# A two-layer decoder trunk with a hierarchical mixture of experts: the router taken tile by tile, and its tables split

## The chip, the core and the metric

One core of a Trainium2 chip runs the whole kernel in one launch. The metric is the device time of that launch in microseconds (us); lower is better.

## What is computed

The input x has 512 rows of 1024 elements, float32; `mem` has 256 rows. Two layers follow one another. Each mixes the tokens (layer 0 by pooling and spatial gating, layer 1 by a gated short convolution), attends with 4 heads to `mem`, and then sends every token to 2 of 32 experts. After each of the three parts x becomes LayerNorm(ALPHA * x + part). The part that the change touches is the last:

```python
logits_g = x32 @ wr_g + br_g                      # 4 groups
g_sel = argmax(logits_g);  gate_g = softmax(logits_g)[g_sel]
logits_e = (x32 @ wr_e[g_sel]) + br_e[g_sel]      # 8 experts of the group
top_v, top_i = lax.top_k(logits_e, 2)
gates = gate_g * softmax(top_v)
# tokens sorted by expert, padded to blocks; per block of expert e:
hid = silu(xblk @ w1[e]) * (xblk @ w3[e])         # 1024 -> 512
y[token] += gate * (hid @ w2[e])                  # 512 -> 1024
```

## The kernel before

**Engines.** Each engine has its own program; semaphores order them. SP issues all weight loads. PE (TensorE) does the products, ACT (ScalarE) drains banks and rounds the high parts, DVE (VectorE) forms the low parts, the norms and the router, POOL (GpSimd) the small loads and the gathers.

**Banks and ring.** `schedule()` (L63) names every product, a job, and gives it one of eight banks of PSUM, in turn (`job`, L73) or by hand (`job_at`, L69). A job waits until the bank's job before it is drained. `place_tiles()` (L222) gives each 2 MB weight tile a slot: the six of the ring, area_x and area_kv. SP issues the tiles strictly in the stream's order, each after its slot's release. In the expert loops the slots follow `SLOT_ORDER` (L49): seven in layer 0, eight in layer 1.

**Products outside the experts** are made from three passes (high by high, high by low, low by high) at L698. `split_weights` forms high parts on ACT (L1133) and low parts on DVE (L1374).

**Router.** `layer_norm` (L1377) makes x in four tiles of 128 rows; at the wo product tiles 0 and 1 are turned (L740) and routed (L914) before the last rows are multiplied (`ROUTE_AT`, L59), and DVE takes their logits between the norms of tiles 2 and 3 (L1760). `router` on DVE (L1563) then works on all four tiles at once: best group, first and second expert (`first_of`, L1548, four operations each), the mask `chosen`. PE's `rank` (L918) counts, with `before` and `ones` as stationary operands, how many rows ahead chose each expert. DVE computes from the ranks each assignment's block (an expert's first block holds 64 rows, further ones overflow into 16 more) and its row there, builds `at_slot` and `at_block`, and PE's `slot_table` (L929) turns these into the token of each slot. DVE writes `from_row`; POOL gathers the rows by it from a copy of x in HBM (`gather`, L1826). DVE then prepares the overflow blocks and the gates, and `gate_table` (L938) follows behind pair 0's first product. POOL's order (L1814, L1881): the powers of the norm, gb for the next norm, four stores of x rows (L1817) once all of x is ready, an iota, the wait for `rows_known`; in layer 0 then the router weights and biases of layer 1 (L1805 to L1811), and the gathers.

**Expert loop.** 16 pairs of experts per layer, six weight tiles each: w1 and w3 of the one, w1 and w3 of the other, the two w2. PE's order for a pair p (L1017): first hidden product (`hidden`, L969, 16 matmuls of 64 columns for each of its two tiles), the first four products of pair p - 1 back to tokens (L1014, L1015), second hidden product, turn, transposes of pair p + 1's rows, further products back, and the output product (`expert_out`, L992, drawn at L1001). A tile's slot is released when its whole product is filled. DVE multiplies the hidden halves (L1676) and adds to x (L1696); at p = 0 `take_gates` (L1660) stands between the two hidden multiplications.

**Keys and values of layer 1** depend on `mem` only. In layer 0 two key tiles are loaded ahead of the first loop and multiplied in four pieces (`key_piece`, L787) between the steps of the router; the value tile 0 is multiplied in the loop ahead of and behind the first product of pair 6 (`V_PAIR`); the value tile 1 in two pieces after the loop (L1095, L1097), with the transposes of tile 0 between them. Their banks:

```python
for m in range(MT):
    job_at((turn[0] + 2 * TT - MT) % BANKS, "v", 1, 1, m)
    xt_jobs(3 * l + 3, ((0,), (1, 2, 3))[m])
```

`xt_jobs` moves `turn` by two in the first round, so that piece 1 has the bank of the transposes of tile 0, which is drained by DVE's `low_xt` (L1361), behind the split of the next weights (L1765).

## Time and profile before

| | |
|---|---|
| median of 3 runs | 1751.1 us (1750.83 to 1751.11) |
| profiled execution, own time | 1751.14 us |
| its span, first to last instruction | 1749.0 us |
| mean granted TensorE clock | 0.963 |
| PE busy with matmuls | 1588.2 us, 91% |
| DVE / ACT / POOL busy | 686.9 / 340.6 / 88.2 us |
| moved by DMA | 490.45 MB, mean 280 GB/s |

The shares are averages over stages of different kinds. The span runs: layer 0's mixer and attention to about 324, its router to 380, its expert loop to 855; then the same for layer 1, with its router from 1219 to 1255 and its loop to 1722; the rest is the last norm. An engine's idle time is put down to what ended it ("<-"). The chain is followed back from the last instruction. A granted clock of 1.00 is 2.4 GHz, 0.50 is 1.2 GHz. Matmuls of float32 appear as two passes each (x32 for 16).

### The profile page before, as it was taken

The numbers are of one execution on the slowest core, as the hardware profiler recorded it, in microseconds if no ns is written. First come the engines' busy times: TensorE is split into PE (matmuls) and PEld (weight loads), VectorE is DVE, ScalarE is ACT, GpSimd is POOL, SyncE is SP. The second block draws the span as 40 slices with busy tenths as digits, with TensorE's granted clock in tenths as the row PEclk, the third lists the DMA queues.
The fourth block names the chain that finished last, engine by engine and source line by source line (L and its number), as shares of the span: only waits on it lengthen the run. The fifth ranks groups of instructions, "written<-read, shape, count | busy, mean of one in ns | idle before, by whom it ended". The sixth has DMA issues, their size and how long they took to land.

```text
span 1749.0 us, 17711 instructions
## 1 busy us (share of the span) xinstructions
PE 1588.2 (91%) x7312; PEld 944.9 (54%) x7312; DVE 686.9 (39%) x1065; ACT 340.6 (19%) x530; POOL 88.2 (5%) x118
## 2 busy tenths in 40 slices
PE   7999999979999999899879998999599998999994
PEld 5879877854434434343358877867333443343432
DVE  4666344422332323223544267145423332233336
ACT  3224341111111111111121222240011111111110
POOL 3000000110000000000000001001000000000000
PEclk9999999889999999999999999999599999999997
DMA  8324411759999999999632222115599999999992
GB/s 281 113 73 169 145 49 49 284 164 426 426 427 422 425 425 428 426 427 427 270 120 97 96 96 74 47 74 205 213 415 427 426 427 426 427 426 427 427 426 84
DMA packets 67761, 490.45 MB, mean 280 GB/s; under 512 B 6992, under 2 KB 7072, under 8 KB 43104
## 3 DMA queue, kind: packets, MB, share of 16 engines
q1 hardware_dynamic: 59248, 468.73, 65.4%
q0 software_dynamic: 8432, 20.55, 3.4%
q8 instruction: 62, 1.02, 0.2%
q14 instruction: 19, 0.16, 0.0%
HBM read 491.35 MB, written 6.29 MB: 285 GB/s over the span
## 4 chain that ended last, share of the span: by engine, by line
PE 65%; DMA 27%; DVE 5%; issue 2%; ACT 1%; SPq 1%; POOL 0%; DVEq 0%; POOLq 0%
PE ps L698 29%; DMA ring<-in_w_dram 21%; PE ps L977 17%; PE ps L1001 6%; DMA area_x<-in_w_dram 4%; PE ps L859 2%; PE ps L882 2%; PE ps L740 2%; PE ps L1014 1%; PE ps L793 1%; PE ps L1015 1%; PE ps L960 1%; DVE xs L1394 1%; PE ps L801 1%; DVE stats L1340 1%
## 5 line engine op out<-in xcount | busy, mean ns | idle before, releaser
L977 PE MATMUL ps<-ring,area_b 128*64 128x512 f32 x1648 | 462.5, 604 | 40.0 <-DMA ring<-in_w_dram 27.5
L977 PEld LDWEIGHTS ps<-ring,area_b 128*64 128x64 f32 x1648 | 152.4, 139 | 263.6 <-issue 261.4
L1676 DVE TENSOR_TENSOR area_a<-area_a,ps 64x512 f32<-64x512 f32 x64 | 69.3, 1082 | 456.9 <-ACT area_a L1241 456.9
L1001 PE MATMUL ps<-ring,area_a 128*64 128x512 f32 x816 | 228.2, 599 | 1.0 <-ACT area_a L1245 0.6
L1374 DVE TENSOR_TENSOR w_lo<-ring,w_hi 128x2048 fp32r<-128x2048 f32 x50 | 112.4, 2288 | 119.7 <-ACT w_hi L1133 119.6
L1696 DVE TENSOR_TENSOR xs<-xs,ps 128x512 f32<-128x512 f32 x240 | 151.1, 682 | 20.2 <-PE ps L1015 18.5
L1241 ACT ACTIVATE area_a<-ps 64x512 f32<-64x512 f32 x64 | 37.9, 592 | 534.5 <-PE ps L977 534.5
L1001 PEld LDWEIGHTS ps<-ring,area_a 128*64 128x64 f32 x816 | 70.5, 138 | 110.3 <-issue 109.6
L1683 DVE SCALAR_TENSOR_TENSOR y_lo<-ps,gate_of,y_hi 128x512 fp32r<-128x512 f32 x64 | 48.0, 750 | 205.0 <-ACT y_hi L1250 205.0
L977 PE MATMUL ps<-area_x,area_b 128*64 128x512 f32 x272 | 121.8, 601 | 4.6 <-DMA ring<-in_w_dram 4.6
L1133 ACT ACTIVATE w_hi<-ring 128x2048 fp32r<-128x2048 f32 x50 | 93.1, 1913 | 115.2 <-PE ps L698 107.4
L1014 PE MATMUL ps<-y_hi,selector 128*128 128x512 f32 x256 | 110.5, 432 | 2.3 <-DVE xs L1696 2.2
L1015 PE MATMUL ps<-y_lo,selector 128*128 128x512 f32 x256 | 100.7, 393 | 0.0
L698 PE MATMUL ps<-x_hi,w_hi 128*128 128x512 f32 x384 | 96.8, 395 | 2.9 <-issue 2.9
L698 PE MATMUL ps<-x_hi,w_lo 128*128 128x512 f32 x384 | 95.1, 390 | 0.0
L698 PE MATMUL ps<-x_lo,w_hi 128*128 128x512 f32 x384 | 94.9, 389 | 0.0
L1250 ACT ACTIVATE y_hi<-ps,gate_of 128x512 fp32r<-128x512 f32 x64 | 44.0, 687 | 224.8 <-PE ps L1001 224.8
L698 PEld LDWEIGHTS ps<-x_hi,w_hi 128*128 128x128 f32 x384 | 72.9, 191 | 18.9 <-issue 3.7
L698 PEld LDWEIGHTS ps<-x_hi,w_lo 128*128 128x128 f32 x384 | 72.4, 189 | 15.2
L698 PEld LDWEIGHTS ps<-x_lo,w_hi 128*128 128x128 f32 x384 | 72.1, 188 | 15.0
L1828 POOL DMA_INDIRECT area_b<-x_rows,from_row x32 | 31.9, 997 | 764.9 <-PE ps L960 718.9
L1014 PEld LDWEIGHTS ps<-y_hi,selector 128*128 128x128 f32 x256 | 48.1, 188 | 38.9 <-issue 29.3
(211 smaller groups left out, 1793.4 us busy)
## 6 DMA issues: line engine op xcount, KB each, us to landing
ring<-in_w_dram SPq DMA_DIRECT2D x154, 2048.0 KB, 23.5
area_x<-in_w_dram SPq DMA_DIRECT2D x26, 2048.0 KB, 25.1
area_kv<-in_w_dram SPq DMA_DIRECT2D x12, 2048.0 KB, 25.9
ring<-in_w_in_odd_dram SPq DMA_DIRECT2D x6, 2048.0 KB, 8.1
ring<-in_wk_x_dram SPq DMA_DIRECT2D x4, 2048.0 KB, 7.8
ring<-in_wv_x_dram SPq DMA_DIRECT2D x4, 2048.0 KB, 8.1
ring<-in_wq_x_dram SPq DMA_DIRECT2D x4, 2048.0 KB, 7.8
ring<-in_wo_x_dram SPq DMA_DIRECT2D x4, 2048.0 KB, 8.1
```

Of the source, the lines that this page charges most:

```text
L698: mm = pe.matmul(dst, stationary, moving, start=(n == 0 and k == 0), stop=(n == 2 and k == KD - 1))
L977: mm = pe.matmul(dst[half * SLOTS:(half + 1) * SLOTS, :], xgt[:, k, b * SLOTS:(b + 1) * SLOTS], w[half][:, k * HID:(k + 1) * HID], start=( ...
L1001: mm = pe.matmul(dst[b * SLOTS:(b + 1) * SLOTS, :], hidt[b][:, q, :], w[b][:, q * D + h * HALF:q * D + (h + 1) * HALF], start=(q == 0), st ...
L1014: pe.matmul(dst, stationary, y_hi[:, h, :], start=True, stop=False)
L1015: pe.matmul(dst, stationary, y_lo[:, h, :], start=False, stop=True).then_inc(*at_.fills("C", p, n))
L1133: act.activation(w_hi[number % 2][:, ks, :], tile_view(slot, KD)[:, ks, :], ACT.Copy).then_inc(w_hi_set, 1)
L1241: act.activation(silu_sb, ps[0:SLOTS, H_BANKS[b], :], ACT.Silu).then_inc(at_.silu_done, 1)
L1250: act.activation(y_hi[:, h, :], ps[:, Y_BANKS[h], :], ACT.Copy, scale=gate_column(at_, p)).then_inc(at_.y_hi_set, 1)
L1374: dve.tensor_tensor(w_lo[number % 2][:, ks, :], tile_view(slot, KD)[:, ks, :], w_hi[number % 2][:, ks, :].bitcast(F32), ALU.subtract).then ...
L1676: dve.tensor_tensor(hid[b].rearrange("s (q p) -> s p q", q=4), silu_sb.rearrange("s (p q) -> s p q", q=4), ps[SLOTS:P, H_BANKS[b], :].rear ...
L1683: dve.scalar_tensor_tensor(out=y_lo[:, h, :], in0=ps[:, Y_BANKS[h], :], scalar=gate_column(at_, p), in1=y_hi[:, h, :].bitcast(F32), op0=AL ...
L1696: add = dve.tensor_tensor(acc, acc, ps[:, CHUNK_BANKS[n], :], ALU.add)
```

## The change

The router's choice is made tile by tile (`choose`), tiles 0 and 1 between two norms, tile 2 before tile 3's logits, with two operations for each "first of the best" where there were four. PE adds the first three tiles into the ranks before the fourth mask is known. The row in an expert's first block is taken straight from the rank, and the token table covers first blocks only, in half columns (twice as many matmuls, 64 columns each). Overflow blocks and gates are worked out after that, and their tables are built behind pair 0's second hidden product and its first turn.

Further: x rows are stored as each tile is ready, ahead of the load of gb; the loads of layer 1's router weights move to pair 5 of the loop. Of layer 1's two key tiles one is multiplied in four quarters between the router's steps, and the other goes into the loop of layer 0 at pair 3; the value tile moves from pair 6 to pair 8. Slot 0 comes first in layer 0's order, and slot 1 is free after the last quarter. In the first and last pair of each layer a tile holds the first (or second) half of both matrices, in two 1 MB loads, products start with the first of them and release it at half (`mid_filled`). The banks of value tile 1's two pieces are counted from one fixed base. The core of the diff:

```diff
+SLOT_ORDER = ((0, 4, 5, 2, 3, AREA_X, 1), (1, 0, AREA_KV, 4, 5, 2, 3, AREA_X))
...
+LOOP_TILES = {3: "k", 8: "v"}
+LOOP_TILE = {"k": 1, "v": 0}
+V_SLOT, ROUTER_PAIR = 2, 5
+HALVED = (0, PAIRS - 1)
+MID_FILLS = 3
...
-            k_job(1, 1, 0)
         job("table", l)
-        if l == 0:
-            k_job(1, 1, 1)
+        quarter(2)
+        quarter(3)
         for p in range(PAIRS):
...
             stream.append(("kept", ("v", 1, 1), ("v", 1, 1, MT - 1)))
+            tail_bank = turn[0] + 2 * TT - MT
             for m in range(MT):
-                job_at((turn[0] + 2 * TT - MT) % BANKS, "v", 1, 1, m)
+                job_at((tail_bank + m) % BANKS, "v", 1, 1, m)
...
+            landed[slot] += 32 if p in HALVED else 16
+            if p in HALVED and j % 2 == 0:
+                release[slot] = ("mid", MID_FILLS * (len(HALVED) * l + HALVED.index(p)) + j // 2 + 1)
+            else:
+                release[slot] = ("filled", (("H", l, p, 0), ("H", l, p, 1), ("Y", l, p, 1))[j // 2])
         elif kind in ("turn", "kept"):
...
+                for n, (w, e, k) in enumerate((((w1, a, 8), (w3, a, 8)), ((w1, b, 8), (w3, b, 8)),
+                                               ((w2, a, 4), (w2, b, 4)))[j // 2]):
+                    rows_of = w[l, bass.ds(e, 1)].rearrange("o (p k) n -> p (o k n)", k=k)
+                    sp.dma_start(place_[:, n * 2048:(n + 1) * 2048],
+                                 rows_of[:, j % 2 * 2048:(j % 2 + 1) * 2048]).then_inc(signal, 16)
...
             def rank(l):
                 dst, done = begin("rank", l)
+                pe.wait_ge(chosen_ready, TT * l + 3)
+                one = lambda t: chosen[:, t * EXPERTS:(t + 1) * EXPERTS]
+                pe.matmul(dst[:, 0:3 * EXPERTS], before[:, :], chosen[:, 0:3 * EXPERTS], start=True, stop=False)
+                pe.matmul(dst[:, EXPERTS:3 * EXPERTS], ones[:, :], chosen[:, 0:2 * EXPERTS], start=False, stop=False)
+                pe.matmul(dst[:, 2 * EXPERTS:3 * EXPERTS], ones[:, :], one(0), start=False, stop=False)
+                last, total = (dst[:, n * EXPERTS:(n + 1) * EXPERTS] for n in (3, 4))
+                for t in range(3):
+                    for whole in (last, total):
+                        pe.matmul(whole, ones[:, :], one(t), start=False, stop=False)
+                pe.wait_ge(chosen_ready, TT * l + 4)
+                pe.matmul(last, before[:, :], one(3), start=False, stop=False)
+                pe.matmul(total, ones[:, :], one(3), start=False, stop=True).then_inc(done, 1)
+            def by_block(dst, slots, values):
+                for n in range(2 * TT):
+                    t, c = n // 2, n % 2
+                    for h in range(2):
+                        mm = pe.matmul(dst[h * SLOTS:(h + 1) * SLOTS, :], slots[:, t, c, :], values(t, c, h),
+                                       start=(n == 0), stop=(n == 2 * TT - 1))
+                return mm
             def slot_table(l):
                 pe.wait_ge(place_ready, l + 1)
                 dst, done = begin("table", l)
+                by_block(dst[:, 0:PAIRS], at_slot, lambda t, c, h: at_num[:, t, c, h:EXPERTS:2]).then_inc(done, 1)
             def gate_table(l):
                 pe.wait_ge(gates_placed, l + 1)
                 dst, done = begin("gate_table", l)
+                by_block(dst[:, 0:PAIRS], at_slot, lambda t, c, h: at_gate[:, t, c, h:EXPERTS:2])
+                pe.wait_ge(more_placed, l + 1)
+                by_block(dst[:, PAIRS:PAIRS + MORE], at_more_slot,
+                         lambda t, c, h: at_more_in[:, t, c, :, h * MORE // 2:(h + 1) * MORE // 2]).then_inc(done, 1)
...
+                if at_.ahead or p not in HALVED:
+                    at_.wait_drained(pe, "X", p, 1)
                 dst = take(at_, "H", p, b)
+                if not at_.ahead and p in HALVED:
+                    for k in range(KD):
+                        if k % 4 == 0:
+                            at_.wait_drained(pe, "X", p, k // 4)
+                            w = tile_of(2 * b + k // 4)
+                        for half in range(2):
+                            mm = pe.matmul(dst[half * SLOTS:(half + 1) * SLOTS, :], xgt[:, k, b * SLOTS:(b + 1) * SLOTS],
+                                           w[:, half * 2048 + k % 4 * HID:half * 2048 + (k % 4 + 1) * HID],
+                                           start=(k == 0), stop=(k == KD - 1))
+                        if k == 3:
+                            mm.then_inc(mid_filled, 1)
+                    mm.then_inc(*at_.fills("H", p, b))
+                    return
...
+                    for part in range(2):
+                        w = tile_of(4 + part)
+                        for h in range(2):
+                            for q in range(2):
+                                for b in range(2):
+                                    at_col = b * 2048 + q * D + h * HALF
+                                    mm = pe.matmul(dsts[h][b * SLOTS:(b + 1) * SLOTS, :], hidt[b][:, 2 * part + q, :],
+                                                   w[:, at_col:at_col + HALF],
+                                                   start=(part == 0 and q == 0), stop=(part == 1 and q == 1))
+                            if part:
+                                mm.then_inc(*at_.fills("Y", p, h))
+                        if part == 0:
+                            mm.then_inc(mid_filled, 1)
+                    return
...
+                        loop_piece(extra, 0)
                     hidden(at_, p, 0, tile_of)
-                    if l == 0 and p == V_PAIR:
-                        value_piece(1, 0, 1)
-                    if p == 0:
-                        gate_table(l)
-                    else:
+                    if extra:
+                        loop_piece(extra, 1)
+                    if p:
                         back_to_tokens(at_, p - 1, range(4))
                     hidden(at_, p, 1, tile_of)
                     hidden_turned(at_, p, 0)
+                    if p == 0:
+                        gate_table(l)
                     if p + 1 < PAIRS:
...
                 transpose_x(3 * l + 2, [2])
                 route(l, 2)
+                quarter(0)
                 transpose_x(3 * l + 2, [3])
                 route(l, 3)
+                quarter(1)
                 rank(l)
                 slot_table(l)
+                quarter(2)
+                quarter(3)
...
+            def first_of(out, values, top, best):
+                weight = weight_e[:, 0:values.shape[1]]
+                link(dve.scalar_tensor_tensor(out=out, in0=values, scalar=top, in1=weight, op0=ALU.is_equal, op1=ALU.mult))
+                link(dve.tensor_reduce(best, out, AX.X, ALU.max))
+            def choose(l, t):
+                one = lambda v: v[:, t:t + 1]
+                lg = logits[:, t, 0:GROUPS]
+                link(dve.tensor_reduce(one(gmax), lg, AX.X, ALU.max))
+                first_of(w_g, lg, one(gmax), one(mg))
+                link(dve.tensor_scalar(w_g, w_g, one(mg), -BIG, ALU.not_equal, ALU.mult))
+                link(dve.tensor_tensor(lm.rearrange("p (g e) -> p g e", g=GROUPS),
+                                       logits[:, t, GROUPS:].rearrange("p (g e) -> p g e", g=GROUPS),
+                                       w_g.unsqueeze(2).broadcast_to([P, GROUPS, PER_GROUP]), ALU.add))
+                link(dve.tensor_reduce(one(v0), lm, AX.X, ALU.max))
+                first_of(w_e, lm, one(v0), one(m0))
+                link(dve.tensor_scalar(oh[:, t, 0, :], w_e, one(m0), None, ALU.is_equal))
+                link(dve.scalar_tensor_tensor(out=lm, in0=oh[:, t, 0, :], scalar=-3 * BIG, in1=lm, op0=ALU.mult, op1=ALU.add))
+                link(dve.tensor_reduce(one(v1), lm, AX.X, ALU.max))
+                first_of(w_e, lm, one(v1), one(m1))
+                dve.scalar_tensor_tensor(out=chosen[:, t * EXPERTS:(t + 1) * EXPERTS], in0=w_e, scalar=one(m1),
+                                         in1=oh[:, t, 0, :], op0=ALU.is_equal, op1=ALU.add).then_inc(chosen_ready, 1)
+                link(dve.tensor_scalar(oh[:, t, 1, :], w_e, one(m1), None, ALU.is_equal))
             def take_logits(l, ts):
...
+            def route_first(l):
+                take_logits(l, ROUTE_FIRST)
+                for t in ROUTE_FIRST:
+                    wait_drained(dve, "route", l, t)
+                    choose(l, t)
...
+                take_logits(l, [2])
+                wait_drained(dve, "route", l, 2)
+                choose(l, 2)
+                dve.memset(xg[0], 0.0).then_inc(xg_cleared, 1)
+                take_logits(l, [3])
+                wait_drained(dve, "route", l, 3)
+                choose(l, 3)
+                all_ = [P, TT, 2, EXPERTS]
+                link(dve.tensor_tensor(at_num.rearrange("p t c e -> p t (c e)"), oh.rearrange("p t c e -> p t (c e)"),
+                                       number_t[:, :].unsqueeze(2).broadcast_to([P, TT, 2 * EXPERTS]), ALU.mult))
+                wait_filled(dve, "rank", l)
+                ranks = bank("rank", l)[:, 0:TT * EXPERTS].rearrange("p (t e) -> p t e", t=TT)
+                link(dve.tensor_tensor(prod, oh, ranks.unsqueeze(2).broadcast_to(all_), ALU.mult))
+                link(dve.tensor_reduce(pos, prod, AX.X, ALU.add))
+                slots = [P, 2 * TT, SLOTS]
+                wide = lambda v: v.rearrange("p t c s -> p (t c) s")
+                each = lambda v, n: v.rearrange("p t c -> p (t c)").unsqueeze(2).broadcast_to([P, 2 * TT, n])
+                dve.tensor_tensor(wide(at_slot), each(pos, SLOTS), iota_s[:, :].unsqueeze(1).broadcast_to(slots), ALU.is_equal)\
+                   .then_inc(place_ready, 1)
+                dve.memset(xg[1], 0.0).then_inc(xg_cleared, 1)
+                wait_filled(dve, "table", l)
+                dve.tensor_scalar(from_row[:, 0:PAIRS], bank("table", l)[:, 0:PAIRS], float(INVALID), None, ALU.add)\
+                   .then_inc(rows_known, 1)
+                dve.wait_ge(rows_known, l + 1)
+                dve.tensor_copy(token_of[:, 0:PAIRS], from_row[:, 0:PAIRS]).then_inc(*is_drained("table", l))
+                link(dve.tensor_tensor(exp_g, logits[:, :, 0:GROUPS], gmax.unsqueeze(2).broadcast_to([P, TT, GROUPS]), ALU.subtract))
                 dve.tensor_tensor(dexp, v1, v0, ALU.subtract).then_inc(gate_in_ready, 1)
                 for n in range(2):
                     link(dve.memset(scan[n][:, 0:EXPERTS // 2], 0.0))
...
+                link(dve.tensor_tensor(prod, oh, slot.unsqueeze(2).broadcast_to(all_), ALU.mult))
+                link(dve.tensor_reduce(place_n, prod, AX.X, ALU.add))
+                link(dve.tensor_copy(place[:, :], place_n.rearrange("p t c -> p (t c)")))
                 link(dve.tensor_scalar(place_lo[:, :], place[:, :], SLOTS - 1, None, ALU.bitwise_and))
...
+                    part = slice(h * MORE // 2, (h + 1) * MORE // 2)
...
+                dve.tensor_tensor(at_gate, oh, gates[:, :, :].unsqueeze(3).broadcast_to(all_), ALU.mult).then_inc(gates_placed, 1)
+                dve.tensor_tensor(at_more_in[:, :, :, 1, :], at_more, gates[:, :, :].unsqueeze(3).broadcast_to([P, TT, 2, MORE]),
+                                  ALU.mult).then_inc(more_placed, 1)
...
-                link(dve.tensor_copy(gate_of[SLOTS:P, :], bank("gate_table", l)[SLOTS:P, 1:BLOCKS:2]))
+                table = bank("gate_table", l)
+                dve.tensor_copy(gate_of[:, 0:PAIRS], table[:, 0:PAIRS])
+                dve.tensor_copy(gate_of[:, PAIRS:], table[:, PAIRS + MORE // 2:PAIRS + MORE])
+                link(dve.tensor_scalar(from_row[:, PAIRS:], table[:, PAIRS:PAIRS + MORE // 2], float(INVALID), None, ALU.add))
+                link(dve.tensor_copy(token_of[:, PAIRS:], from_row[:, PAIRS:]))
...
-                           between=lambda t: take_logits(l, ROUTE_FIRST) if t == 3 else None)
+                           between=lambda t: route_first(l) if t == 3 else None)
                 router(l)
...
-                for t in range(TT):
-                    pool.dma_start(x_dram[l][t * P:(t + 1) * P, :], xs[:, t, :]).then_inc(x_stored, 16)
+                load_gb(3 * l + 2)
                 pool.iota(iota_t, [[1, S]], base=0, channel_multiplier=0, allow_small_or_imprecise_dtypes=True)\
                     .then_inc(iota_ready, 1)
...
+                    if p == ROUTER_PAIR and l + 1 < DEPTH:
+                        load_router(l + 1)
+                        load_biases(l + 1)
...
-                powers(TT)
-                load_gb(3 * l + 2)
+                for t in range(TT):
+                    powers(1)
+                    pool.wait_ge(x_ready, TT * (3 * l + 1) + t + 1)
+                    pool.dma_start(x_dram[l][t * P:(t + 1) * P, :], xs[:, t, :]).then_inc(x_stored, 16)
                 dispatch(l)
```

Not shown: the new names and areas of the small tables, ACT's drains in the same new order, layer 1's waits for four key jobs, and the constants `number_t` (token number) and `weight_e` (32 less the index).

## Rows read from the trace of the kernel before

**Rows 1.** The page's slices of the span: GB/s in 40 equal parts.
```profile
GB/s 281 113 73 169 145 49 49 284 164 426 426 427 422 425 425 428 426 427 427 270 120 97 96 96 74 47 74 205 213 415 427 426 427 426 427 426 427 427 426 84
```

**Rows 2.** Chain of waits, router and loop of layer 0: start us, us.
```profile
328.86 1.97 PE ps L740 x8
...
344.69 13.90 PE ps L793 x64
...
367.12 9.26 DMA area_b<-x_rows,from_row
...
380.09 9.89 PE ps L977 x32
389.98 1.92 PE ps L943 x16
...
402.36 7.09 PE ps L1001 x32
...
429.35 7.02 PE ps L1001 x32
```

**Rows 3.** DMA issues at 351, 825, 1680; all stores: us to landing.
```profile
ring<-in_w_dram SPq DMA_DIRECT2D x1, 2048.0 KB, 7.8
...
ring<-in_w_dram SPq DMA_DIRECT2D x1, 2048.0 KB, 20.9
...
area_x<-in_w_dram SPq DMA_DIRECT2D x1, 2048.0 KB, 31.4
...
x_rows<-xs POOLq DMA_DIRECT2D x8, 512.0 KB, 21.1
```

**Rows 4.** Timeline of SP's queue: the last tile issued in each expert loop.
```profile
826.54 0.33 SPq L620 DMA_DIRECT2D ring<-in_w_dram  x1
...
1682.49 0.43 SPq L620 DMA_DIRECT2D area_x<-in_w_dram  x1
```

**Rows 5.** Chain of waits, router and first product of layer 1.
```profile
1222.15 3.61 PE ps L914 x16
...
1242.49 3.67 PE ps L934 x16
1247.66 4.08 DMA area_b<-x_rows,from_row
...
1255.43 9.13 PE ps L977 x32
```

**Rows 6.** Timeline, layer 0, before the last norm tile: idle before in brackets.
```profile
318.21 0.69 DVE L1423 SCALAR_TENSOR_TENSOR work<-xs,ps 128x512 f32<-128x512 f32 x1 [6.81 <-PE ps L698]
...
325.27 1.95 PE L914 MATMUL ps<-wr,area_x 128*128 128x36 f32 x16 [0.78 <-ACT area_x L1104]
```

**Rows 7.** Busy time by stretch, each engine; then granted clock.
```profile
336.00:338.00 2.00, 2.00 (x6) 1.64 (x5) 1.76 (x8) 0.00 (x0) 0.00 (x0) 0.50 1.04 428
338.00:340.00 2.00, 2.00 (x11) 1.72 (x11) 1.77 (x7) 0.00 (x0) 0.00 (x0) 1.00 0.96 406
```

**Rows 8.** Timeline of DVE, router of layer 1, two operations.
```profile
1235.23 0.18 DVE L1601 TENSOR_SCALAR work<-work 128x32 f32<-128x32 int32 x1
...
1240.02 1.29 DVE L1621 TENSOR_TENSOR area_a<-place,iota_s 128x512 f32<-128x512 int32 x2
```

**Rows 9.** The page's groups: weight loads of 64 and of 128 columns.
```profile
L977 PEld LDWEIGHTS ps<-ring,area_b 128*64 128x64 f32 x1648 | 152.4, 139 | 263.6 <-issue 261.4
...
L698 PEld LDWEIGHTS ps<-x_hi,w_hi 128*128 128x128 f32 x384 | 72.9, 191 | 18.9 <-issue 3.7
```

**Rows 10.** Chain of waits, end of the loop of layer 0.
```profile
837.79 7.10 PE ps L977 x32
...
848.25 7.04 PE ps L1001 x32
...
896.85 130.84 PE ps L698 x576
```

**Rows 11.** Timeline of PE: the second value piece after the loop.
```profile
884.63 8.55 PE L801 MATMUL ps<-ring,area_e 128*128 128x512 f32 x16 [8.64 <-DVE x_lo L1359]
```

222 lines of the change are left out of this document (89 added, 133 removed).

## The prediction

> **What bounds the kernel now.** The profiled execution took 1751.14 us, its span is 1749.0 us; the median of the runs shown is 1751.1, so sums made against the one hold for the other. I read the slices first: in two long stretches the DMA engines move 422 to 428 GB/s [rows 1], slice after slice. These are the two expert loops, and there the stream of weight tiles (2 MB each) is the limit. The chain of waits agrees: late in both loops it runs through landings of weight tiles. So the end of a loop is fixed by three things: when the full ring is first released, how many tiles follow, and what is left to do when the last one lands. In layer 0 the first product of pair 0 ends at 389.98 [rows 2] and releases two tiles; a tile issued into an empty queue lands after 7.8 us [rows 3], so 397.8. The last one, 89 tiles on, is issued at 826.54 [rows 4] and lands 20.9 later [rows 3], at 847.4: 5.05 us a tile, gathers included. In layer 1: release 1264.56 [rows 5], first landing 1272.4, last at 1682.49 + 31.4 = 1713.9 [rows 3, 4], 87 tiles on: 5.07 each. What runs before a loop is worth its time once for once, if it moves the release that gates the stream; after the last landing everything counts.
>
> **Before the loop, layer 0.** Route 2 ends at 327.2 [rows 6]. The first key quarter (16 passes; 64 take 13.90 [rows 2], so 0.217 each) holds PE to 330.7, past 328.86 where tile 3's transposes began [rows 2]. Tile 3's transposes, copy and product took 1.97 + 0.73 + 3.61 = 6.3 at the lower clock [rows 2, 5]; at the upper one PE's parts halve (route 2's product took 1.95 [rows 6]), 3.5. The granted clock is 0.50 at 336 and 1.00 at 338, after PE had been idle in pieces and then busy [rows 7] (the levels are 1.2 and 2.4 GHz). The quarter fills one of those holes but may itself run slow: product 3 ends between 334.2 and 340.5; I take 336.0.
> DVE then takes 14 linked operations to the last chosen mask, on one tile, where it took 19 on four. One of 32 elements is 0.18 and 0.21 with its link [rows 8]: 3.2 with the logits, 339.2. The choices of tiles 0 and 1 (2 x 15 x 0.21 = 6.3) lie in DVE's 6.81 us wait for tile 3's residual [rows 6]; without that cover they would delay tile 3, which has slack of some 4 us more on its second half. Rank is 22 passes at 0.12 (16 took 1.92 [rows 2]) behind the second quarter (339.5): 342.1. The place then takes three operations, two of 256 elements (between 0.18 and 0.65 [rows 8], 0.43) and one of 512 (0.65): 1.7, so 343.8, where 27 operations stood. The table has 32 passes of 64 columns where there were 16 of 128; the trace has none so small. Bounds: half a pass (0.06) and a whole one (0.12); I take 0.085, scaled as the weight loads of 64 and 128 columns stand, 139 to 191 ns [rows 9]: 2.7, 346.5. DVE 0.25, POOL 0.85 (as 1246.8 to 1247.66): the gather is issued at 347.6 and lands 4.1 later if alone [rows 5]. Before, seven router and bias loads stood ahead of it on POOL, and it took 9.26 beside a tile [rows 2]. Now PE is the later one: quarters 3 and 4 hold it to 353.5. Transposes and copies (3.7 at the lower clock) 3.0, plus 2.5 for a clock that drops over rank and table (0 to 7): the first product starts at 359.0 instead of 380.09 [rows 2].
> The Trainium skill ("TensorE: Matmul & The Clock Gate", LDWEIGHTS) prices a weight load by its columns, 64 at half of 128; by that the table would be 1.9 us and the gate tables below 3.9. "TensorEngine Tiling (Array Packing)", Instruction Overhead, warns against tiling a dimension that is already small; by it the passes keep their price and the two would be 3.8 and 7.7. The nearest row (0.12, 128 columns) shows neither.
>
> **Pair 0.** Gate tables now are 64 passes behind turn 0, and DVE must read them before it multiplies hidden 1: 5.4 for the passes (3.8 to 7.7), then 3.9 of copies, product and turn. The old 1.9 gap between the products goes [rows 2]. Length: 7.1 + 7.0 + 9.3 + 7.1 = 30.5 (it was 29.4). DVE's overflow chain (some 40 operations, 12.5 us by their sizes) runs from 346.8 to 359.5, hidden under the first product, which ends at 366. Even with PE free at the gather's landing that product would end at 362; past that point the chain would cost us for us.
>
> **The key tile in the loop** is the one thing that is paid back. Pairs take 26.9 while PE leads (402.36 to 429.35 [rows 2]). Pair 0 ends at 389.5, pair 2 at 443.3; piece, product, piece (21.1) release the key tile's slot at 464.4. SP issues in order, so the tile that goes there holds up all behind it: it lands at 472.2, and 72 follow at 5.05: 835.8, against 847.4. That is 11.6 of the 21.1 gained: one more tile in the saturated stream, and the hole. The value tile at pair 8: pair 3 ends at 484.3, pair 7 at 591.9, the slot is free at 613.0 and can be landed in by 620.8, while the stream comes to it at 472.2 + 31 x 5.05 = 628.8. With 8 us in hand it costs nothing. The mid releases of pair 0 save the wait of one half product, but this is gated later and counts as nothing here. Last pair in halves: when a tile of hidden 1 lands, half a product remains, 3.5 instead of 7.1 [rows 10]; the second product starts 3.5 earlier (844.7) and its second half at 848.2, just behind the landing at 847.4. **Layer 0: 11.6 + 3.5 = 15.1.**
>
> **Between the layers.** PE stood 8.64 us before the second value piece, until DVE's low copy of tile 0 drained its bank [rows 11]; that copy waits behind the weight split on DVE. With banks numbered from a fixed base, piece 1 takes the next bank, free since the loop. It starts at 876.0 and takes 7.0 instead of 8.55, since PE doesn't stop; transposes follow at 883 instead of 893, tile 3 being ready at 879.4, and the first product comes at 886.8 for 896.85 [rows 10]. w_lo is there at 883.9. Next late would be ACT's high copies. From there PE is dense for 130.84 us [rows 10], so it all counts. **10.0** (bounds 0 and 10).
>
> **Layer 1.** Product 3 still ends at 1225.8 [rows 5]. Chosen 1228.9; but PE has 18 early rank passes at 0.22 behind product 3: 1229.8, four more, 1230.7; place 1232.4. Table at the lower clock: 16 took 3.67 [rows 5], 32 at 0.72 of it 5.3 (3.7 to 7.3): 1237.7. Gather issued 1238.8 instead of 1247.66. Weights and store moved at full rate until about 1243 before; 1.5 MB of the stores now go early, 3.5 us less, so the gather overlaps little: 5.1. First product 1247.6 (1255.43). With no extra tile in this loop, the first slot that pair 0's output product gives back gates the stream: 9.1 + 7.0 + 9.3 + 3.5 = 28.9, 1276.5; landing 1284.3, 83 more at 5.07: 1705.1 against 1713.9. 8.8, tail 3.5, less 1 for a slower second product (0 to 3). **11.3.**
> Queues: POOL issues a row store (0.53) between two powers, whose inputs come 2 us later; gb goes behind the last. SP issues six more DMAs in a halved pair at 0.4, far from its limit.
>
> **Sum:** 15.1 + 10.0 + 11.3 = 36.4; 1751.1 - 36.4 = **1714.7 us**, chance 0.50.
>
> **Rivals.**
> A. Between the layers another wait ends last (ACT's copies, the bank's older use), and nothing is gained there: 1725. For it: four engines meet there. Against: the idle is put down to one release. 0.15.
> B. The gather waits for the last row store. Stores landed 21.1 us after issue beside the burst [rows 3]: 329.4 + 21.1 = 350.5 and 1219.5 + 21.1 = 1240.6; plus gathers of 9.26 as in layer 0. Layer 0 loses 4, layer 1 about 4: 1722. Against: six transfers shared that time, now three. 0.12. "DMA: Bandwidth & Descriptors" of the Trainium skill (Queues, rings) has engines take turns between queues by packets, which speaks against the full 21.
> C. PE keeps the upper clock through rank, table and pair 0, narrow passes at half price: 4 + 2 in layer 0, 4 in layer 1: 1705. 0.13.
> D. The lower clock is granted from 336 to the first product and again in pair 0 of both layers, and the value tile stalls too: 10 + 3 + 3 + 4: 1735. 0.07.
> E. Slower: 1 MB halves expose their fixed part. A tile alone lands in 7.8, in the queue in 5.05, so 2.8 is covered by what is in flight. If none of it were for the 24 extra transfers, 67 us: 1782; it decides above 36.4 of 67, 54% exposed. Against: queued tiles land back to back in every loop row. 0.03. "DMA: Bandwidth & Descriptors" of the Trainium skill (Bandwidth) has 1 MB reach 341 GB/s where 16 MB reaches 425; by that figure the 24 halved tiles would lose 1.2 each, 29 us, an estimate for transfers that are alone.
>
> **Numbers.** Range 1703 to 1730: C's end and most of A and B inside, D and E out, the bounds of table, gates and clock added partly. A measurement here can tell 0.2% (3.5 us). Faster 0.95, within 0.01 (D with more), slower 0.04 (E, or the loop of layer 0 bound by PE to its end).
>
> **What would show it.** First product at 359 and, 25 us earlier than above, 1222.5 (the PE line of `hidden`), with the gather landed before PE is free in layer 0; a DMA hole of a few us near 455 to 465; last landings near 836 and 1680; no idle before the second value piece; the second half of the last output product right behind the landing; 24 more weight issues. The sum is wrong if DMA slices show under 420 GB/s elsewhere in the loops, if `hidden` of pair 1 waits for a tile, if the granted clock is 0.50 in the router of layer 0 for more than 10 us, or if DVE's overflow chain ends after the first product.

## The result, and the profile after

The changed kernel takes **1701.0 us** (median of 4 runs, 1699.1 to 1701.6), the kernel before beside it 1751.0; the ratio is 0.9718, 95% interval 0.9701 to 0.9735. The profiled execution took 1700.75 us, its span is 1698.5 against 1749.0: 50.5 less, where the prediction had 36.4. The result lies 2 us below the range, and 13.7 below the forecast.

By the three places of the prediction: the output product that ends layer 0's loop ends at 833.33 instead of 855.29, 22.0 (foretold 15.1); the first product of layer 1 stands at 862.97 instead of 896.85 [rows 10], another 11.9 (10.0); the mixer and attention of layer 1 give 0.4 back; layer 1 takes 17.1 off (11.3). Each place gave more than foretold, the two routers with their pair 0 most of all.

Layer 0, the chain of waits of the changed kernel (start us, us, what), to hold against [rows 2]:

```profile
327.66 5.22 PE ps L834 x16
...
334.54 1.95 PE ps L957 x16
336.49 3.53 PE ps L834 x16
...
340.61 1.34 PE ps L972 x12
...
342.50 0.43 DVE work L1692
...
344.16 1.11 PE ps L982 x32
345.27 8.79 PE ps L834 x32
...
355.89 13.88 PE ps L1035 x64
370.17 1.98 PE ps L982 x64
...
375.20 7.09 PE ps L1072 x32
```

L834 are the key quarters, L957 the route of tile 3, L972 part of the rank, L1692 the first operation of the place, L982 the tables, L1035 both hidden products of pair 0, L1072 its output product. Up to the place the steps come when they were foretold: route 3 ends at 336.49 (336.0), rank is done before 342.5 (342.1), the table starts at 344.16 (343.8). Then the first surprise: the table's 32 passes take 1.11 us, **0.035 each where 0.085 was taken**, and the gate tables' 64 take 1.98, 0.031 each. These are the passes' shares of a whole stretch. Before, 128-column passes had cost 0.12; the rank's twelve here, 128 columns too, cost 0.11.

The key tile's hole, busy time by stretch (PE, PEld, DVE, ACT, POOL, then granted clock, share of DMA, GB/s):

```profile
440.00:445.00 5.00, 5.00 (x25) 3.20 (x25) 0.00 (x0) 0.60 (x1) 0.00 (x0) 1.00 1.00 282
445.00:450.00 5.00, 5.00 (x26) 1.47 (x22) 0.00 (x0) 0.00 (x0) 0.00 (x0) 1.00 1.00 371
...
455.00:460.00 5.00, 5.00 (x23) 3.56 (x23) 2.09 (x4) 0.60 (x1) 0.00 (x0) 1.00 0.57 170
```

The hole of 455 to 460 is the wait for the key tile's slot (DMA share 0.57). The dip at 440 to 450 has share 1.00: the engines are taken, but move less. There the small loads of layer 1's router run. Both are measured below, the first by moving the tile and the second by moving the loads.

Between the layers, the timeline of the changed kernel:

```profile
857.82 4.49 DVE L1464 TENSOR_TENSOR w_lo<-ring,w_hi 128x2048 fp32r<-128x2048 f32 x2
...
862.23 4.87 DVE L1449 TENSOR_TENSOR x_lo<-ps,x_hi 128x512 fp32r<-128x512 f32 x8
862.97 3.78 PE L731 MATMUL ps<-x_hi,w_hi 128*128 128x512 f32 x8 [4.04 <-DVE x_lo L1449]
```

The second value piece no longer waits for its bank (it starts at 847.59; the 8.64 of [rows 11] are gone). But half of that wait has moved on: the first product of layer 1 waits 4.04 us for the same low copy of tile 0, whose bank it takes over, and that copy still stands behind the weight split.

Layer 1, chain of waits, to hold against [rows 5]:

```profile
1198.74 1.92 PE ps L982 x32
...
1201.69 6.04 DMA area_b<-x_rows,from_row
...
1210.70 16.38 PE ps L1035 x64
...
1227.47 1.98 PE ps L982 x64
...
1232.50 8.78 PE ps L1072 x32
```

At a granted clock of 0.50 the table takes 1.92 (0.060 a pass; 5.3 us were foretold), at 1.00 the gate tables take 1.98 again. The gather takes 6.04, not 5.1: weight tiles still moved beside it to 1206. Then both loops run as before at 421 to 428 GB/s, but for the slice with the two dips (365), as the page's slices of the changed kernel show ([rows 1] before):

```profile
GB/s 273 134 75 161 162 50 58 217 374 421 365 428 425 421 427 426 426 428 424 335 124 99 100 99 91 34 71 236 312 400 427 426 426 426 428 426 428 427 423 118
```

### The profile page after: what moved, and what is told of

Same layout as the page of the kernel before. It is cut to its first block, busy times and chain, and to the rows that moved or that the text cites. A ratio compares the mean times of both kernels' runs of the same rounds, so it can differ in the third digit from the quotient of the medians.

```text
span 1698.5 us, 18141 instructions
## 1 busy us (share of the span) xinstructions
PE 1580.7 (93%) x7464; PEld 938.9 (55%) x7464; DVE 702.3 (41%) x1151; ACT 341.0 (20%) x532; POOL 89.0 (5%) x119
## 4 chain that ended last, share of the span: by engine, by line
PE 71%; DMA 21%; DVE 4%; issue 2%; ACT 1%; SPq 1%; DVEq 0%; POOLq 0%
PE ps L731 30%; PE ps L1045 16%; DMA ring<-in_w_dram 15%; PE ps L1085 6%; DMA area_x<-in_w_dram 5%; PE ps L1035 3%; PE ps L1098 2%; PE ps L1072 2%; PE ps L1099 2%; PE ps L902 2%; PE ps L925 2%; PE ps L773 1%; PE ps L1014 1%; PE ps L834 1%; DVE xs L1484 1%
## 5 line engine op out<-in xcount | busy, mean ns | idle before, releaser
L1045 PE MATMUL ps<-ring,area_b 128*64 128x512 f32 x1424 | 401.0, 598 | 27.2 <-DMA ring<-in_w_dram 18.1
L1045 PEld LDWEIGHTS ps<-ring,area_b 128*64 128x64 f32 x1424 | 130.1, 138 | 223.0 <-issue 223.0
L1085 PE MATMUL ps<-ring,area_a 128*64 128x512 f32 x736 | 198.4, 595 | 0.0
L1085 PEld LDWEIGHTS ps<-ring,area_a 128*64 128x64 f32 x736 | 60.9, 137 | 95.9 <-issue 95.9
```

The costliest lines, as they stand in the source:

```text
L1045: mm = pe.matmul(dst[half * SLOTS:(half + 1) * SLOTS, :], xgt[:, k, b * SLOTS:(b + 1) * SLOTS], w[half][:, k * HID:(k + 1) * HID], start=( ...
L1085: mm = pe.matmul(dst[b * SLOTS:(b + 1) * SLOTS, :], hidt[b][:, q, :], w[b][:, q * D + h * HALF:q * D + (h + 1) * HALF], start=(q == 0), st ...
```

## The experiments

Each is one edit of the changed kernel, the last one two; times are medians of 4 runs, each beside the kernel before. Profiled executions differ by up to 4.6 us in where the route of tile 3 starts (330.6 to 335.2), so small effects are read from a stretch's length and not from its position. One length of each layer serves throughout, from pair 1's first hidden product to the end of the last output product. In layer 0 it is 451.2 us in the changed kernel and 450.7 to 451.6 in the seven experiments that leave the loop's tiles and halves as they are (450.8 in the middle of the eight); in layer 1 430.1, and 429.6 to 432.0 in ten (430.4). Each comes from one profiled execution per kernel, so a difference inside these spreads, 0.9 and 2.4, shows nothing.

**The price of a narrow pass, taken twice.** The loop of `by_block`:

```diff
-                for n in range(2 * TT):
+                for n in 2 * tuple(range(2 * TT)):
```

> Every pass of the gather's table and of the gate tables is made twice (32 more and 64 more in each layer), into the same places. Theory (such a narrow pass costs 0.031 to 0.035 at the upper clock and 0.060 at the lower): 1.1 and 2.0 more in layer 0, 1.9 and 2.0 more in layer 1, all of it on the path, 7.0 in all: 1708. Rival, the price that the prediction took (0.085 each at the upper clock): 2.7, 5.4, 5.3 and 5.4 more, 18.8: 1720. A third: the passes are covered by something else on the path (a copy, the link to DVE), and the time stays within 3 of 1701.

1709.6 us, ratio 0.977 (0.9744 to 0.9796): 8.6 more. Chain of waits, layer 0:

```profile
345.02 2.42 PE ps L982 x64
...
371.89 3.85 PE ps L982 x128
379.32 9.40 PE ps L1072 x32
```

32 more passes cost 1.31, 64 more cost 1.87; in layer 1 they cost 1.70 and 1.87. That is 6.75, 0.03 a pass at the upper clock and 0.04 to 0.05 where it was the lower one for a part or the whole. What goes beyond it is in part the clock: layer 0's output product behind the doubled tables takes 9.40 instead of 7.09. The rival price (18.8) is out, and the passes do lie on the path.

**Why so little.** The same passes, lower column half first and then the upper:

```diff
-                for n in range(2 * TT):
-                    t, c = n // 2, n % 2
-                    for h in range(2):
+                for h in range(2):
+                    for n in range(2 * TT):
+                        t, c = n // 2, n % 2
```

> The passes of both tables in another order: all of the lower column half first, then all of the upper, where the changed kernel alternates between the halves from pass to pass; their number and sizes stay. Theory A (the low price of 0.031 to 0.035 comes from two passes in different column halves running beside each other): apart each costs about twice as much, 0.06 to 0.07, the table of layer 0 takes 2.2 for 1.11, the gate tables 4.0 for 1.98, and the time is near 1708. Theory B (a pass of 64 columns on a few moving rows simply costs that little, whichever half follows): table and gate tables keep 1.1 and 2.0, and the time stays within 2 of 1701.

1707.9 us, ratio 0.9769 (0.9742 to 0.9797): 6.8 more, with not a pass added. Chain of waits, layer 0:

```profile
343.89 2.33 PE ps L982 x32
...
372.22 3.22 PE ps L982 x64
379.23 8.72 PE ps L1072 x32
```

The table doubles (2.33 for 1.11; the granted clock fell to 0.50 in its second half), layer 1's goes from 1.92 to 3.21, the gate tables from 1.98 to 3.22. Why not from 1.98 to twice that shows when the gate tables' passes are counted alone. Each line below counts the passes (first x) that have begun since shortly before the first one, up to a later and later time, all at a granted clock of 1.00. This kernel, halves apart:

```profile
372.10:372.50 0.40, 0.35 (x6) 0.35 (x7) 1.00 1.05 451
372.10:372.86 0.76, 0.71 (x12) 0.71 (x13) 1.00 0.95 410
372.10:373.06 0.96, 0.91 (x19) 0.91 (x20) 1.00 0.95 410
372.10:373.42 1.32, 1.27 (x25) 1.27 (x26) 1.00 1.01 434
```

The changed kernel, and the kernel before with its passes of 128 columns:

```profile
370.05:370.50 0.45, 0.40 (x14) 0.40 (x15) 1.00 0.93 400
370.05:370.90 0.85, 0.80 (x28) 0.80 (x28) 1.00 0.99 424
```

```profile
389.85:390.50 0.65, 0.59 (x5) 0.59 (x6) 1.00 0.00 0
389.85:391.50 1.65, 1.59 (x14) 1.59 (x15) 1.00 0.70 119
```

While one half's passes follow one another, 6 begin in 0.36 us, 0.06 each: half of the 0.11 of a 128-column pass (9 in 1.00). Around 372.96, where the lower half's passes end and the upper's begin, 7 begin in 0.20, 0.03 each, the rate of the alternating kernel (14 in 0.40). After that it is 6 in 0.36 again. So theory A holds, and its price of 0.06 for a pass alone; its 4.0 for the gate tables came out at 3.22 because the order still changes halves at three places. The order also changes something else: alternating neighbours take the same stationary operand, and those of one half do not. That isn't what makes them cheap, since at 372.96 the neighbours' operands differ as well. And the 0.06 goes with the stationary columns, as far as the rows reach: the rank's 128-column passes with 32 moving columns cost 0.11, as those with 52 did before; here it is 16 to 20. "TensorEngine Tiling (Array Packing)" of the Trainium skill (Key Properties) says that different tiles of the array can load and multiply in parallel; these runs agree, 0.03 against 0.06 a pass. The Instruction Overhead section of the same page, as the prediction read it, would have had a pass keep its price; the trace speaks against that here, since even passes of one half cost 0.06 for 0.11.

**The gather's place free of the overflow chain.** DVE's operations from `scan` to `more` (9.0 us here) moved ahead of the place:

```diff
                 wait_filled(dve, "rank", l)
+                ... scan, slots, overflow places and blocks
                 dve.tensor_tensor(prod, oh, ranks..., ALU.mult)
                 link(dve.tensor_reduce(pos, prod, AX.X, ALU.add))
```

> DVE builds the whole overflow chain (scan, slots, blocks: 8.7 us of linked operations) before the place, as the kernel before did in effect; the place itself is still taken from the rank, and all else stays. Theory (the gather's place free of that chain is the core of the router's gain): the table comes 8.7 later in both layers; layer 0 had 0.6 us between the gather's landing and PE's end with the key quarters, so some 7 to 8.7 of it reach the first product; layer 1 takes all 8.7 (PE waits for the gather there): 16 to 18 more, 1717 to 1719. Rival 1 (the chain's operations overlap something I don't see, or the gather is late for another reason): under 8 more in all, below 1709. Rival 2 (a later gather also meets weight tiles, as the 9.26 of the kernel before did): 20 to 26 more, 1721 to 1727.

1719.2 us, ratio 0.9821 (0.9805 to 0.9838): 18.2 more. Chain of waits, both layers:

```profile
354.88 1.89 PE ps L982 x32
...
1219.80 1.92 PE ps L982 x32
1222.75 4.06 DMA area_b<-x_rows,from_row
```

From the start of route 3 to the table it is 20.26 instead of 11.30, in layer 1 19.04 instead of 10.09. (In layer 0 this length is 9.62 where the key quarter ahead of route 3 ran at the lower clock, as in the changed kernel, and 11.30 where the one behind it did, as here.) In layer 1 two of the nine come back: with the stream's tiles all landed, the gather takes 4.06 instead of 6.04. Of the parts tried alone this is the largest, and neither rival holds.

**Gate tables beside the first product.** `gate_table` called ahead of pair 0's transposes:

```diff
                 at_ = main[l]
+                gate_table(l)
                 gathered_rows(at_, 0, 0)
```

> PE makes the gate tables ahead of the first transposes of pair 0 instead of behind hidden 1's first half of work; nothing else moves. Theory (they stand beside the first product because DVE's chain ends only when that product starts): PE waits for DVE until about 357 in layer 0 and 1212 in layer 1, then 2.0 of passes and 2 to 3 of transposes, so the first products start some 5 and 6 later, and 2.0 each comes back behind them: 6 to 8 more, 1707 to 1709. Rival (the work is the same and PE had slack either way): within 2 of 1701.

1710.8 us, ratio 0.9782 (0.9766 to 0.9799): 9.8 more. Timeline of PE, both layers:

```profile
354.19 2.05 PE L982 MATMUL ps<-area_a 128*64 128x16 f32 x64 [2.42 <-DVE area_a L1762]
...
1213.69 3.61 PE L982 MATMUL ps<-area_a 128*64 128x16 f32 x64 [11.14 <-DVE area_a L1762]
```

PE waits for DVE as expected. The time is 2 us over the expectation, and the clock can account for it: both hidden products of layer 0 take 16.48 for 13.88. In layer 1 it nearly cancels, as the tables take 3.61 at the lower level and the output product 7.09 where the changed kernel's takes 8.78.

**The router loads of layer 1** issued on POOL ahead of the gathers, as before (the two calls `load_router(l + 1)`, `load_biases(l + 1)` moved back in front of the gathers).

> The router's weights and biases of the next layer are again issued on POOL ahead of the gathers (seven issues in layer 0), as before the change. Theory (the move of these loads is what lets the gather of layer 0 be issued at 346.4, but PE is busy with the last two key quarters to 354, so only what goes beyond that cover counts): the gather is issued 3 to 6 later and lands 3 to 5 later, of which 0 to 3 reach the first product: 1701 to 1704. Rival (the gather is late by all of it and by contention with the loads): 1705 to 1707.

1702.6 us, ratio 0.9737 (0.9718 to 0.9755). The gather is issued at 349.25, 6.3 behind the end of the table instead of 1.1, and PE waits 1.35 for it. The first product comes 22.84 behind the start of route 3, against 21.28 in the changed kernel at the same clock. So 1.6 of the 5.2 reach it; as the prediction had it, the key quarters hide the most of these issues. The time itself, 1.5 more, is no difference that four runs from 1698.2 to 1706.7 can tell. The stretches of the loop:

```profile
440.00:445.00 5.00, 5.00 (x24) 2.58 (x24) 0.00 (x0) 0.60 (x1) 0.00 (x0) 1.00 1.02 433
...
450.00:455.00 5.00, 5.00 (x25) 4.39 (x24) 0.84 (x1) 0.00 (x0) 0.00 (x0) 1.00 0.32 138
455.00:460.00 5.00, 5.00 (x24) 3.02 (x24) 2.48 (x4) 0.60 (x1) 0.00 (x0) 1.00 0.55 154
```

Without the loads there is no dip at 440 (433 GB/s for 282), but the stream then comes sooner to the key tile's slot and waits longer for it. The loop takes 450.7 as elsewhere: ahead of this hole the dip costs its end nothing that shows.

**The key tile in the loop.** `LOOP_TILES = {6: "v"}`, the second key tile and its two pieces back ahead of the loop, and the value tile and the order of the slots with it (slot 0 last):

> The key tile of pair 3 goes back ahead of layer 0's loop (both its pieces of 7 us behind the four quarters), with its slot; one tile fewer in the loop, no hole at 440 to 460. Theory (the key tile in the loop is paid back nearly whole: one tile of 5.05 in the stream and a hole of some 7): the first product of layer 0 starts some 14 later than 355.9, near 370; the last landing of layer 0 comes 14 less 12, about 2 later; 1703. Rival 1 (the hole costs nothing, since the stream catches up): only the 5.05 come back, 1710. Rival 2 (the hole is larger than the trace shows): within 1 of 1701 or below it.

1706.6 us, ratio 0.976 (0.9743 to 0.9776): 5.6 more. Chain of waits, the first product:

```profile
367.63 13.88 PE ps L1039 x64
```

From route 3 to the first product 35.15 instead of 21.28, 13.9 more; the loop from pair 1 on 443.6 for 450.8, 7.2 less. So of the 13.9 that the move gains, 7.2 are paid back: a tile's 5.05, which leaves 2.2 for the hole. The theory had made the hole 7 and was wrong there, as was the prediction, which let 9.5 of 21.1 go. The tile in the loop is worth some 6 (5.6 by the time, 6.7 by the stretches).

And the same tiles later in the loop:

```diff
-LOOP_TILES = {3: "k", 8: "v"}
+LOOP_TILES = {6: "k", 11: "v"}
```

> Key tile at pair 6 instead of 3, value tile at pair 11 instead of 8: the slot is free when the stream comes to it. Theory (the hole near 440 to 460, where the engines moved 282 and 170 GB/s, sets the end of layer 0's loop): the hole goes and the last landing of layer 0 comes 4 to 7 earlier; but PE's own line has only some 2 us behind it there (pairs of 26.9 against tiles of 5.05), so the time is 1698 to 1700, or a new wait shows at the value tile. Rival (PE is the bound of layer 0's loop now, and its work is the same wherever the pieces stand): within 1 of 1701.

1697.1 us, ratio 0.970 (0.9684 to 0.9717), the shortest time of all. By stretch:

```profile
445.00:450.00 5.00, 5.00 (x26) 1.64 (x24) 1.72 (x3) 0.00 (x0) 0.00 (x0) 1.00 0.97 374
...
455.00:460.00 5.00, 5.00 (x25) 1.67 (x25) 1.46 (x3) 0.69 (x1) 0.81 (x1) 1.00 1.00 424
```

The hole of 455 to 460 is gone (424 GB/s for 170), the dip of the router's loads stays (374), and layer 0's loop takes 449.1 for 450.8, 1.7 less (448.3 in the last experiment below, which has the same edit). Only this much can be put down to the edit: of the 3.1 between the two profiled executions, 2.2 stand ahead of the loop already, since route 3 starts at 332.35 here and at 334.54 in the changed kernel.

**Halves.** No pair halved, `HALVED = ()`, and then pair 0 alone, `HALVED = (0,)`:

> No pair is halved: 24 tiles go whole again in both layers (2 MB landings, releases by the whole). Theory (halves save at the tail only, some 2.4 us in each layer, since behind the last landing PE is the bound, and cost the stream nothing): the last output product of each layer ends 2 to 4 later, the time is 1705 to 1709. Rival 1 (1 MB pieces cost the stream as much as they save at the tail): within 2 of 1701, with the last landing of each layer some 2 to 3 earlier. Rival 2 (the mid releases of pair 0 count in layer 1, where pair 0's first slots gate the stream): 3.5 more in layer 1, 1709 to 1713.

> Pair 0 stays in halves, the last pair goes whole. With no pair in halves the loops took 3.8 (layer 0) and 4.6 (layer 1) more from the first output product to the end of the last. Theory (the tail gives 2.4 of it in each layer, the early release of pair 0's half tiles the other 1.3 to 2.2): here 2.4 to 3 more in each layer, time 1706 to 1707. Rival (all of it is the tail, as the prediction had it for layer 0, 3.5 each): 3.5 to 4.5 more in each, 1708 to 1710. A second rival (the releases of pair 0 carry it): within 1 in each layer, 1701 to 1703.

Without any, 1709.2 us, ratio 0.9773 (0.9747 to 0.9798): the loops take 453.3 and 434.8, 2.5 and 4.4 more. With pair 0 alone, 1705.4 us, ratio 0.9753 (0.9732 to 0.9773): 453.2 and 433.5, 2.4 and 3.0 more. So the last pair's halves are worth 2.4 and 3.0. Pair 0's early releases give nothing in layer 0; the 1.3 of layer 1 lies within that length's spread of 2.4 and is not shown. The time of the first of these runs lies just above its theory's range; 1.7 of its 8.2 is the clock under layer 0's first output product (8.78 for 7.09). The end of layer 0's loop with whole tiles, chain of waits:

```profile
798.81 22.12 DMA ring<-in_w_dram
...
821.06 7.10 PE ps L1045 x32
...
831.52 7.04 PE ps L1085 x32
```

In the changed kernel no landing stands between 788.92 and the end: with halves the last pair is bound by PE, not by the stream, which fits a tail of 2.4 and not 3.5.

**Between the layers: the bank.**

```diff
-                job_at((tail_bank + m) % BANKS, "v", 1, 1, m)
+                job_at((turn[0] + 2 * TT - MT) % BANKS, "v", 1, 1, m)
```

> The one edit gives the value pieces of layer 1 back the bank order of before, counted back from the turn; all else is the changed kernel (1701.0). Theory (the 11.9 us gained between the layers come from the bank alone): the second value piece waits again for the low copy of tile 0 (8.64 idle before it in the kernel before), the first product of layer 1 starts some 11 to 12 later, at 974 to 975 of the span instead of 862.97 plus the same, that is near 874.5, and the whole takes 1711 to 1713. Rival (what freed the second piece is not its bank but the earlier end of the loop's last product or of the copies): the first product stays within 2 of 863 and the time within 3 of 1701.

1714.4 us, ratio 0.9806 (0.9777 to 0.9835): 13.3 more. Timeline of PE:

```profile
838.27 7.10 PE L844 MATMUL ps<-ring,area_e 128*128 128x512 f32 x16
...
862.29 9.53 PE L844 MATMUL ps<-ring,area_e 128*128 128x512 f32 x16 [15.31 <-DVE x_lo L1449]
```

The bank alone carries the gain here: from the last output product to the first product of layer 1 it is 42.97, where the changed kernel takes 29.66 and the kernel before took 41.56. The wait it removes is 15.31 now, not the 8.64 of [rows 11]: the value piece of the changed kernel starts right behind the loop, the low copy does not.

**What is late next there.** DVE makes the low copy of tile 0 ahead of the first weight split (`low_xt(3 * l + 3, 0)` moved up):

> Between the layers DVE makes the low copy of tile 0 ahead of the first weight split, and those of tiles 1 to 3 behind it. Theory (the first product of layer 1 now waits for its bank, drained by that low copy, 4.04 idle): it starts some 3 earlier (near 860), and the whole path behind it moves by as much: 1697 to 1699. Rival 1 (the split itself or x_ready is as late: the wait only changes its name): within 1 of 1701. Rival 2 (the split's later end holds up the second product of the group): slower by up to 2.

1701.2 us, ratio 0.9723 (0.9707 to 0.974): no difference. Timeline of PE:

```profile
861.04 1.20 PE L731 MATMUL ps<-x_hi,w_lo 128*128 128x512 f32 x4 [0.83 <-DVE w_lo L1464]
...
864.72 3.13 PE L731 MATMUL ps<-x_lo,w_hi 128*128 128x512 f32 x8 [2.48 <-DVE x_lo L1449]
```

The first product comes 3.3 closer behind the loop (26.41 for 29.66), and 0.83 + 2.48 are lost again at the next two waits for DVE. Its weight split and the low copies, some 9.4 us together, fill the stretch in either order; naming the wait that ends last did not name the work that is too long.

**The last two edits together:**

> Two edits together: the loop's key and value tiles at pairs 6 and 11 (alone: layer 0's loop 2.1 shorter), and the low copy of tile 0 ahead of the first weight split (alone: the first product 3.3 earlier, but the third product of the group then waits 2.5 for DVE, 0.5 left). Theory: the two add up, 2.6 below the changed kernel, 1698 to 1699. Rival (a later value tile and the earlier start collide in DVE's or ACT's copies): 1700 or more.

1697.2 us, ratio 0.9697 (0.9681 to 0.9713). Below the changed kernel, but not below the later tiles alone: the second edit adds nothing that these runs can tell.

## Why the prediction missed

Faster was right, and the mechanisms that carry the sum are in the trace; a **size** was off. The step that failed is the term "I take 0.085" for a pass of 64 columns, in "The table has 32 passes of 64 columns" and "Gate tables now are 64 passes". I bounded it by half and the whole of a 128-column pass (0.06 to 0.12). The value, 0.031 to 0.035 at the upper clock, lies below that bound. Two things were wrong in it. The first is the scale: 139 to 191 ns [rows 9] are how long a weight load's record lasts, not how soon the next one follows, and the records of these passes overlap:

```profile
L982 PEld LDWEIGHTS ps<-area_a x192: 132/138/231, 344.2 to 1229.2; 128*64 128x64 f32 x192
```

Each load lasts 138 ns, as foretold, yet passes of one half begin every 0.06 us and not every 0.085: half of the 128-column pass, which is the lower bound. The second is the order: each bound supposed that passes follow one another, and the code alternates between the two column halves, which begins two passes in those 0.06. For the gate tables at the upper clock that is 5.4 foretold, 3.7 at 0.058 a pass (an estimate from the counts above), and 1.98 measured.

What the term cost: table 2.7 for 1.11 and gates 5.4 for 1.98 in layer 0, 5.3 for 1.92 and 5.4 for 1.98 in layer 1; 1.6 + 3.4 + 3.4 + 3.4 = **11.8 of the 14.1** that are missing in the span. All four stand ahead of a release that gates the stream, so they count once for once: with the passes doubled, both loops kept their length (451.6 and 429.6).

The rest, step by step:

- **Layer 0, first product.** 355.89 for 359.0: 1.6 from the table; transposes and copies 1.8 instead of 3.0, since the product starts after the first copy alone; the clock allowance of 2.5 was spent, 1.8 of it, on quarters 3 and 4 (8.79 at a clock between 0.50 and 1.00, for 7.0).
- **Pair 0** took 26.4 for 30.5, 3.4 by the gate tables. The key tile's slot came free at 457.3 for 464.4.
- **Key tile.** The mechanism is there (a hole near 455, one more tile), the price is 7.2 for 9.5.
- **Mid releases of pair 0**, counted as nothing: nothing in layer 0, as foretold behind the key tile's slot; in layer 1 at most 1.3, not told from the spread.
- **Tail**, 3.5 each: 2.4 and 3.0 by the run with whole last tiles. In layer 0 PE takes over as the bound.
- **Between the layers** 11.9 for 10.0; the first product at 862.97 waits for DVE's low copy, where the prediction had named ACT's high copies as the next late.
- **Layer 1.** The table starts at 1232.2 in before's time (foretold 1232.4) and the first product at 1244.2 (1247.6): 3.4 less by the table, 0.9 more by a gather that met the stream for longer, 0.8 less by transposes and copies (2.9 for 3.7). The two hidden products take 16.38 (16.1). The output product ran at the lower clock for 1.7, 8.78 for 7.09, where 1 had been allowed for a slower product.

**The rivals.** A (another wait between the layers takes it all): no, although it took 4.04 of it. B (the gather behind the last row store): no. The gather is issued 1.1 us behind the table, and the stores, by the profile's list of DMA issues, land in 2.9 by the median where it was 21.1 [rows 3]:

```profile
x_rows<-xs POOLq DMA_DIRECT2D x8, 512.0 KB, 2.9
```

C (1705) came nearest. The one half of its reason, narrow passes at half price, is what passes of one half cost; alternating they cost less still. The other half, the upper clock throughout, is not so: the granted clock was 0.50 from 346 to 348 and in layer 1's router from 1188 to 1214. D (two drops and a stall of the value tile): the clock dropped for some 3 us behind layer 0's table and again under layer 1's first output product, and there was no stall. E (halves expose their fixed part): no, they gain 2.5 and 4.4. The 29 us that the prediction estimated from "DMA: Bandwidth & Descriptors" of the Trainium skill (Bandwidth), for transfers that are alone, did not come: in the queue of these runs the halved tiles lose nothing that shows.

That the dip at 440 to 450 is the work of the small router loads rests on three views (it is there where the loads are, also in the run with later tiles, and not where they are issued early: 433 GB/s). It costs the end of this loop nothing that shows, by the run with early loads; what it costs where no wait for a slot follows, as with the later tiles, was not tried.

## What to carry to other kernels

Price an operation by how soon the next one follows it, not by how long its record lasts, and by the order in which it will stand: a bound made of serial passes is no lower bound where neighbours can run side by side, and an order that alternates between column halves is worth keeping (0.03 against 0.06 a pass here). A tile put into a saturated stream costs its landing time plus the hole it makes, and the hole goes when the tile is scheduled where its slot is already free (1.7 us here). A dip in the rate just ahead of such a hole was free here. When a wait is removed, add up the work of the engine that it named: if that work fills the stretch, the next order of it only moves the wait.

## What the hardware did that I had not expected

The clock behind the tables is not the same from run to run. Pair 0's output product of layer 0 took 7.09 us in nine of the thirteen profiled executions from the changed kernel on, and 8.7 to 9.4 in the others, at a granted clock of 0.50 for part of it: in those with doubled tables (9.40) and with the halves apart (8.72), but also in two whose tables were not touched. With the gate tables ahead it was the first hidden products that ran slow (16.48 for 13.88). So some 2 us of any one of these runs are the clock's, and a difference of that size needs the stretches beside the time. By stretch, the kernel with the halves apart:

```profile
374.00:376.00 2.00, 2.00 (x33) 1.86 (x31) 0.49 (x4) 0.00 (x0) 0.00 (x0) 0.93 0.98 418
376.00:380.00 4.00, 2.79 (x12) 1.54 (x12) 1.06 (x2) 1.58 (x3) 0.99 (x1) 0.50 1.02 434
380.00:384.00 4.00, 4.00 (x16) 1.38 (x14) 0.00 (x0) 0.00 (x0) 0.00 (x0) 0.68 0.91 382
```

Ahead of the fall PE had made narrow passes, and then transposes with waits for ACT's copies between them.
